# Layer 1 of a hybrid decoder trunk as one program, attention with stationary values and other lags

## What was changed

The five blocks become one, `layer1_stage`, in which each engine goes on to the next part as soon as its semaphores allow.

- The value products of layer 1's projection start once the first half of the tokens is turned, and go between the remaining groups of transposes (`turn_rows`, `project_values`).
- GpSimd stages block 0 after the split of tile 14 and block 1 beside the last tile; the scores of steps 0 and 1 stand between the two halves of the last tile.
- The three score products of two heads are issued in turn. Masked scores and probabilities lie in four slots (`PR`), instead of two each.
- Values are the stationary operand (128x64), the turned probabilities of four steps the moving one (512 columns), once for each half and key block (`values`). The result is already turned, so the transposes of the output and the division before them go. Instead `inverse_sums` spreads the inverse denominators by a product of a broadcast column with the identity, `scale_gate` multiplies the gate by them and `gate_output` by the output. The lags are 6 (inverse sums), 7 and 8 (values of the previous and the own key block).
- Copies of turned probabilities alternate between VectorE (even steps) and ScalarE (odd steps).
- The parts of the gated output are made by GpSimd; the first 45 of 48 output products of the first group of tokens stand amid the last steps of attention (`ahead`).
- Attention is written out, without loops on the chip.

The core of the diff, from the new function:

```diff
+    WH, WL = (sb(n, [P, 2, KT, P], FR, ctx=ctx) for n in ("WH", "WL"))
+    Q0 = sb("Q0", [P, 2, Q_TILES, P], FR, ctx=ctx)
+    KHL = sb("KHL", [P, 2, 2, 2, 2 * P], FR, ctx=ctx)
...
+    QH, QL, KH, KL = (Q0[:, 0], WH[:, 0]), (Q0[:, 1], WL[:, 0]), KHL[:, 0], KHL[:, 1]
+    WVH = Q0[:].rearrange("p u j q -> p (u j q)").rearrange("p (k c) -> p k c", k=KT)
...
+    QT, SG1, R = AR, VQ, AR
+    PR = QT[:, :, 0:2 * P].rearrange("p (u a) k -> p u a k", a=2)
...
+    PT = [b.rearrange("p a (b j q) -> p a b j q", b=2, j=HT) for b in (GV[:, 0:2, :], COSIN[:, :, :])]
+    OS = GV[:, 3, HB:T].rearrange("p (j q) -> p j q", j=HT)
...
+    def kept_by(t):
+        return t // 2 + 1
+
+    def keep_probs(t):
+        dst = PT[(t // HT) % 2][:, :, :, t % HT, :].rearrange("p a b q -> p (a b) q")
+        return dst, PS[4 + t % 2][:].rearrange("p (c q) -> p c q", c=4)
...
+            for k in range(2):
+                sp.wait_ge(parts, VALUES_SPLIT + 2 * (W1_TILES - 1 + k))
+                sp.dma_start(raw[k], wout1[:, k, :]).then_inc(w_in[k], 16)
+            for k in range(2, KT):
+                sp.wait_ge(s["wo_split"], 2 * k - 2)
+                sp.dma_start(raw[k % 2], wout1[:, k, :]).then_inc(w_in[k % 2], 16)
+            sp.wait_ge(s["staged"], 4 * NB)
+            sp.dma_start(BO, bout1).then_inc(s["rope_in"], 16)
+            sp.wait_ge(s["pv_done"], NB)
+            sp.dma_start(FN, fnorm).then_inc(s["rope_in"], 16)
+            sp.wait_ge(s["turned"], STEPS)
+            for t in range(TT):
+                sp.dma_start(R[:, t, :], h1_dram[:, t, :]).then_inc(row_in[t], 16)
             for t in range(TT):
                 sp.wait_ge(s["normed"], TT + t + 1)
...
+            def output_parts(t):
+                after(pool, "gated", 2 * t + 2)
+                after(pool, "done", t - 1)
+                slot = (t + 1) % 2
+                pool.tensor_copy(WH[:, slot], SG1[:, :, block_tokens(t)]).then_inc(s["high"], 1)
+                pool.wait_ge(s["high"], t + 1)
+                pool.tensor_tensor(WL[:, slot], SG1[:, :, block_tokens(t)], WH[:, slot].bitcast(F), ALU.subtract
+                                   ).then_inc(s["low"], 1)
+
...
+            for n in range(W1_TILES - 4, W1_TILES):
+                pool.wait_ge(w_in[n % 2], 16 * (W0_TURNS + n // 2 + 1))
+                pool.wait_ge(s["tile_done"], n - 1)
+                split_parts(pool, W1[:, n % 2], WH[:, n % 2], WL[:, n % 2], VALUES_SPLIT + 2 * n, parts)
+                if n == W1_TILES - 4:
+                    pool.wait_ge(s["chain"], 4 * (Q_TILES + 2))
+                    pool.wait_ge(s["v_done"], TT)
+                    stage(0)
+            pool.wait_ge(s["tile_done"], W1_TILES - 1)
+            stage(1)
+            pool.wait_ge(s["tile_done"], W1_TILES)
+            weights(0)
+            for n in range(2, NB):
+                after(pool, "s_prod", Q_TILES * (n - 1))
+                stage(n)
+                weights(n - 1)
+            weights(KT - 1)
+            output_parts(0)
+            pool.wait_ge(s["s_prod"], STEPS)
+            output_parts(1)
+            pool.wait_ge(s["rope_in"], 16 * 5)
+            bias(0)
+            bias(1)
+            for t in range(2, TT):
+                output_parts(t)
+                bias(t)
+
         @block.tensor
         def _(pe):
-            pe.wait_ge(split, 2 * KT)
+            def turn_rows(g):
...
+            def scores(g):
+                n, j = divmod(g, Q_TILES)
+                u = n % 2
+                if j == 0:
+                    pe.wait_ge(s["staged"], 4 * n + 4)
+                after(pe, "scored", g - 1)
+                for i, (q, k) in enumerate(((QH, KH), (QL, KH), (QH, KL))):
+                    for a in range(2):
+                        heads = slice(a * C, (a + 1) * C)
+                        last = pe.matmul(PS[2 * (j % 2) + a][:, 0:2 * P], q[u][heads, j, :], k[heads, u, j // HT, :],
+                                         start=(i == 0), stop=(i == 2))
+                last.then_inc(s["s_prod"], 1)
+
+            def turn_probs(t):
+                after(pe, "exped", t + 1)
+                if t >= 2:
+                    before = t - 2
+                    after(pe, "kept_dve" if on_dve(before) else "kept_act", kept_by(before))
+                for a in range(2):
+                    for b in range(2):
+                        last = pe.transpose(PS[4 + t % 2][:, (2 * a + b) * P:(2 * a + b + 1) * P],
+                                            PR[:, t % 4, a, b * P:(b + 1) * P], ident[:])
+                last.then_inc(s["turned"], 1)
+
+            def inverse_sums(half):
+                after(pe, "es_ready", half + 1)
+                after(pe, "scaled", half)
+                for j in range(HT):
+                    for a in range(2):
+                        h = 2 * (HT * (half % 2) + j) + a
+                        last = pe.matmul(PS[7][a * C:(a + 1) * C, j * P:(j + 1) * P], es[:, h:h + 1].to_broadcast([P, C]),
+                                         ident[:], start=True, stop=True)
+                last.then_inc(s["rd_done"], 1)
+
+            def values(half, b):
+                n, jj = divmod(half, 2)
+                if b == 0:
+                    after(pe, "kept_act", 2 * (half + 1))
+                    after(pe, "kept_dve", 2 * (half + 1))
+                    after(pe, "gated", half)
+                for a in range(2):
+                    kv = 2 * jj + a
+                    last = pe.matmul(PS[6][a * C:(a + 1) * C, :], V1[:, n + b, kv * C:(kv + 1) * C],
+                                     PT[half % 2][:, a, b].rearrange("p j q -> p (j q)"),
+                                     start=(b == 0), stop=(b == 1), skip_group_check=True)
+                if b == 1:
+                    last.then_inc(s["pv_done"], 1)
+
+            def output_product(t, i):
+                h, k = divmod(i, KT)
+                cols = slice(h * HB, (h + 1) * HB)
+                for m, (a, w) in enumerate(((WH, WOH), (WL, WOH), (WH, WOL))):
+                    last = pe.matmul(PS[2 * (t % 4) + h][:], a[:, (t + 1) % 2, k, :], w[:, k, cols],
+                                     start=(k == 0 and m == 0), stop=(k == KT - 1 and m == 2), skip_group_check=True)
+                if i == 2 * KT - 1:
+                    last.then_inc(s["done"], 1)
...
+            for g in range(KT):
+                turn_rows(g)
+            for g in range(KT, 2 * KT):
+                turn_rows(g)
+                if g % 2:
+                    project_values((g - KT) // 2)
+            for t in range(TT // 2, TT):
+                project_values(t)
...
+            for n in range(W1_TILES - 2, W1_TILES):
+                pe.wait_ge(parts, VALUES_SPLIT + 2 * n + 2)
+                pe.wait_ge(s["tile_kept"], n - 1)
+                tile_half(n % 2, 0)
+                if n == W1_TILES - 1:
+                    scores(0)
+                    scores(1)
+                tile_half(n % 2, 1).then_inc(s["tile_done"], 1)
+
+            ahead = 0
+            for g in range(2, STEPS + 5):
+                if g < STEPS:
+                    scores(g)
+                if g == 2:
+                    pe.wait_ge(s["tile_kept"], W1_TILES)
+                if g - 2 < STEPS:
+                    turn_probs(g - 2)
+                for part, lag in ((inverse_sums, 6), (lambda half: values(half, 0), 7), (lambda half: values(half, 1), 8)):
+                    half, at = divmod(g - lag, HT)
+                    if at == 0 and 0 <= half < HALVES:
+                        part(half)
+                if g >= STEPS:
+                    if ahead == 0:
+                        pe.wait_ge(s["wo_split"], 2 * KT)
+                        pe.wait_ge(s["low"], 1)
+                        pe.wait_ge(s["scored"], STEPS - 1)
+                    for i in range(ahead, ahead + 3):
+                        output_product(0, i)
+                    ahead += 3
...
+            for g in range(STEPS + 2):
+                t = g - 2
+                if 0 <= t and not on_dve(t):
+                    act.wait_ge(s["turned"], t + 1)
+                    after(act, "pv_done", t // HT - 1)
+                    dst, src = keep_probs(t)
+                    act.activation(dst, src, ACT.Copy).then_inc(s["kept_act"], 1)
+                if g < STEPS:
+                    j = g % Q_TILES
+                    act.wait_ge(s["scored"], g + 1)
+                    for a in range(2):
+                        h = 2 * j + a
+                        ins = act.activation(PR[:, g % 4, a, :], PR[:, g % 4, a, :], ACT.Exp, scale=-1.0,
+                                             bias=nm[:, h:h + 1], accum_out=rs[:, h:h + 1])
+                    ins.then_inc(s["exped"], 1)
+                    if j % HT == HT - 1:
+                        half, hs = g // HT, slice(2 * (j + 1 - HT), 2 * (j + 1))
+                        act.wait_ge(s["es_in"], half + 1)
+                        act.activation(es[:, hs], es[:, hs], ACT.Exp).then_inc(s["es_exp"], 1)
...
```

(38 more changed lines are left out.)

568 lines of the change are left out of this document (194 added, 374 removed).

## The computation

```python
def swa_mixer(h, w_in, b_in, sinks, w_out, b_out):
...
    proj = h @ w_in
    qkv = proj[..., :SWA_QKV] + b_in
    gate = proj[..., SWA_QKV:]
    q, k, v = jnp.split(qkv, [MIX1, MIX1 + SWA_KV], axis=-1)
    pos = jnp.arange(T)
    q = partial_rope(q.reshape(B, T, SWA_Q_HEADS, SWA_HEAD), pos)
    k = partial_rope(k.reshape(B, T, SWA_KV_HEADS, SWA_HEAD), pos)
    v = v.reshape(B, T, SWA_KV_HEADS, SWA_HEAD)
    o = banded_sink_attention(q, k, v, sinks).reshape(B, T, MIX1)
    o = o * jax.nn.silu(gate.astype(f32))
    return (o.astype(h.dtype) @ w_out + b_out).astype(h.dtype)
```

## Baseline

| | us |
|---|---|
| median of 3 runs | 1347.53 |
| lowest and highest run | 1318.09, 1354.32 |
| profiled execution, its own time | 1325.03 |
| its span, first to last instruction | 1323.2 |
| mean granted clock of TensorE in it | 0.943 |
| TensorE busy | 1214.6 (92%) |
| VectorE, ScalarE, GpSimd busy | 525.1, 372.3, 352.9 |

### Its profile

One profiled execution on the slowest core, in us unless ns is written; L12 is line 12 of the kernel. 1 busy time (PEld: TensorE's weight loads), 2 busy tenths in 40 slices (PEclk: granted clock), 3 DMA queues, 4 the chain that ended last, 5 costly groups with the idle time before them and its releaser, 6 DMA issues. The chain is left out here.

```text
span 1323.2 us, 33887 instructions
## 1 busy us (share of the span) xinstructions
PE 1214.6 (92%) x15048; PEld 958.4 (72%) x15048; DVE 525.1 (40%) x913; ACT 372.3 (28%) x827; POOL 352.9 (27%) x250
## 2 busy tenths in 40 slices
PE   3999999999986879999898996999999999999997
PEld 3777777888865666666565643888888878888786
DVE  5288885500002233233233230435530055888333
ACT  6243432401002222322332322201110043554221
POOL 2223323333312112222221121323333362550500
PEclk9999999999996878999899998999999956999999
DMA  4201013431304111111211113111111020012012
GB/s 181 80 32 49 32 32 116 124 111 48 111 21 174 36 52 43 41 55 43 67 27 28 35 33 101 39 64 48 48 48 48 0 69 28 17 34 108 32 48 80
DMA packets 50938, 78.83 MB, mean 60 GB/s; under 512 B 2544, under 2 KB 36096, under 8 KB 50432
## 3 DMA queue, kind: packets, MB, share of 16 engines
q1 hardware_dynamic: 50816, 76.98, 17.7%
HBM read 60.19 MB, written 16.78 MB: 58 GB/s over the span
## 5 line engine op out<-in xcount | busy, mean ns | idle before, releaser
L1510 PE MATMUL ps<-HNH,WH 128*128 128x512 f32 x896 | 354.2, 395 | 6.5 <-DVE WL L1575 3.5
L1510 PE MATMUL ps<-HNL,WH 128*128 128x512 f32 x896 | 350.7, 391 | 0.0
L1510 PE MATMUL ps<-HNH,WL 128*128 128x512 f32 x896 | 350.3, 391 | 0.0
L1510 PEld LDWEIGHTS ps<-HNH,WH 128*128 128x128 f32 x896 | 169.5, 189 | 44.7 <-issue 9.8
L1510 PEld LDWEIGHTS ps<-HNH,WL 128*128 128x128 f32 x896 | 169.4, 189 | 37.0 <-issue 1.9
L1510 PEld LDWEIGHTS ps<-HNL,WH 128*128 128x128 f32 x896 | 169.1, 189 | 35.4
L1871 ACT ACTIVATE GV<-GV,nm 128x256 f32<-128x256 f32 x128 | 64.0, 501 | 84.2 <-DVE nm L1892 83.9
L1831 PE MATMUL ps<-V,GV 128*128 (+1 forms) x512 | 76.3, 301 | 0.6 <-DVE GV L1905 0.5
L1094 PE MATMUL ps<-VQ,BK 128*128 128x512 f32 x128 | 69.9, 651 | 7.6 <-POOL BK L840 5.6
L1831 PEld LDWEIGHTS ps<-V,GV 128*128 128x128 f32 x512 | 74.1, 222 | 2.0 <-DVE GV L1905 0.9
L1892 DVE CUSTOM_DVE_ANT_0 GV<-ps,GV,nsink 128x256 f32<-128x256 f32 x128 | 56.6, 480 | 34.8 <-PE ps L1510 26.7
(11 more groups left out here) (264 smaller groups left out, 1879.0 us busy)
## 6 DMA issues: line engine op xcount, KB each, us to landing
GV<-in_w1t SPq DMA_DIRECT2D x18, 512.0 KB, 3.5
AR<-in_x SPq DMA_DIRECT2D x16, 512.0 KB, 5.7
WA<-in_w0t SPq DMA_DIRECT2D x16, 512.0 KB, 3.5
RAW<-in_w0t SPq DMA_DIRECT2D x8, 512.0 KB, 3.7
bk_dram<-BK SPq DMA_DIRECT2D x1, 4096.0 KB, 17.8
BKS<-bk_dram SPq DMA_DIRECT2D x8, 512.0 KB, 5.9
h_dram<-AR SPq DMA_DIRECT2D x8, 512.0 KB, 3.4
AR<-h_dram SPq DMA_DIRECT2D x8, 512.0 KB, 6.6
```

Of the source, the lines that this page charges most:

```text
L1510: last = pe.matmul(out, a, b, start=(k == 0 and i == 0), stop=(k == n - 1 and i == 2))
```

## Timing with the edit

The edit saved 2.8% of the run time.

| | before | after |
|---|---|---|
| runs beside one another, median (lowest to highest), us | 1335.8 (1318.09 to 1354.32) | 1283.36 (1282.32 to 1287.05) |
| profiled execution, us | 1325.03 | 1282.32 |
| its span, us | 1323.2 | 1280.5 |
| its mean granted clock | 0.943 | 0.961 |
| layer 1 in it, first norm transpose to end, us | 824.93 to 1323.2: 498.3 | 828.18 to 1280.5: 452.3 |

The ratio is 0.972, with a 95% interval of 0.967 to 0.977; it leaves out the runs of a kernel that lie over 1.5% above its fastest, and of the kernel before these are many. In the experiments the kernel before ran another 49 times, from 1310.99 us at a mean clock of 0.954 to 1356.91 at 0.919, median 1329.9. Against that median the changed kernel saves 47 us. The product of time and mean clock stays between 1239 and 1256 us in all 49, so the runs differ almost by the clock alone.

A forecast was written before the change was run, and what follows sets the result against it. TensorE was taken to bound the kernel, through its work, idle time at seams and clock. 1325.0 - 3.5 - 9.5 - 22.5 - 6.2 = 1283.3 us, plus 4 for scatter: 1287, range 1264 to 1330.

The forecast's parts named there:

- Seam of norm and values: Layer 1's norm transposes and value projection: values start about 833.2 instead of 838.8, end at 859.2 instead of 862.8; 3.6 us off.
- Projection tiles and the seam before attention: Tiles unchanged at 196.2 us plus 1.2 for two score steps; first attention transposes at 1060.2 instead of 1063.7, 3.5 off in all.
- Scores: Attention scores with the two heads interleaved: priced at nothing, since the heads overlap before the change.
- Half a block on TensorE: Four of attention's 64 steps: 7.15 us of TensorE work against 8.38, 7.5 with 0.35 for waits; ends 7.15 and 8.2.
- Value products: Attention values with 512 streamed columns: 1.7 us per half block with column halves overlapping, 3.4 as the upper end.
- VectorE and ScalarE: Their busy time per half block of attention: 6.1 and 5.7 us, both below TensorE's 7.15.
- The rival: Evacuation takes over in attention: maximum, copies and multiplications hold TensorE, a half stays at 8.2 us, about 1298; chance 0.11.
- Steps 2 to 63: Attention steps: 15.5 halves x 7.5 = 116.3 us against 125.8 of work before, 9.5 us off.
- Clock: Slow stretch in attention: 8 us at half clock costing 4, so 22.5 us off; ends 26.5 and 0.
- Tail: Last scores to last output product: 93.6 us against 99.8, 6.2 us off; 4 us after the last product stay.
- The 4 us for the scatter: Added to the sum of 1283.3 because the profiled execution before was 22.5 us below the median.
- it goes: Time other runs before lost beyond the profiled one: goes if it is attention's slow stretch, stays if it is layer 0.

The follow-up runs named there:

- values_after_transposes: Changed kernel with all 16 groups of norm transposes ahead of the projection's value products: layer 1 454.7 us against 452.3, median 1279.4 us.
- heads_in_a_row: Changed kernel with head 0's three score products issued before head 1's: layer 1 452.7 us against 452.3, median 1277.4 us.
- copies_on_vector: Changed kernel with all copies of turned probabilities on VectorE: layer 1 462.1 us against 452.3, median 1288.0 us.

## Looking back

### Why the prediction held

Whole time: 1287 predicted, 1283.4 measured. Its own sum is 41.7 us off layer 1; it was 46.0, and layer 0 happened to be 3.25 us longer in the profiled run. The mechanism held in its main parts; that the total comes so close is in part luck, as the terms show: 4.1 before attention (3.5 predicted), 21 for the clock (22.5), 15.7 for the steps (9.5), 5.0 for the tail (6.2).

- **Seam of norm and values**: 3.6 us predicted, 4.1 measured. The time at which the values start was right (8.1 us after the first transpose, predicted 8.3), and so was that of the tiles; the reason was not, and the number is luck. I gave the gain to the interleaving, which is worth 0.7; values_after_transposes gives 3.4 to the borders.
- **Projection tiles and the seam before attention**: as predicted. The staging of block 1 lies beside the last tile, and transposes start 3.9 us after the last tile (predicted 3.5). Taking that cover away cost 2.4 us of layer 1; I had put it at 5.1.
- **Scores**: nothing, shown by heads_in_a_row.
- **Half a block on TensorE**: 7.15 us without waits, 7.5 with 0.35 for waits; measured 7.6. Two errors cancel. I had charged one change of shape for each part, and there are more: before, the value products behind the transposes had the transposes' own shape, and now another shape always follows, so that four transposes last 0.59 us ahead of a part (1109.96 to 1110.55) and 0.58 ahead of scores (1114.26 to 1114.84) instead of 0.49, four times per half; and each part takes 1.01 or 1.02 instead of 0.97. That makes 7.6. And the waits aren't there: TensorE is full. The Trainium skill (TensorEngine Tiling (Array Packing), section Key Properties) says that a change of the tiling mode drains TensorE; the trace agrees, with some 0.1 us at each.
- **Value products**: 1.7 us per half for overlapping halves, 3.4 for none: measured 2 x 1.01 = 2.0 and 2 x 1.86 = 3.7, both with changes of shape.
- **VectorE and ScalarE**: 6.1 and 5.7 us predicted; 94.01 and 80.25 us of 112.0 are 6.4 and 5.4 per half of 7.6. The rival stood nearer than I had it: 0.69 us more copies per second step, or the parts in one step, and TensorE waits. The Trainium skill (TensorEngine Tiling (Array Packing), section PSUM Bottleneck) warns of this; in copies_on_vector TensorE waited 6.8 us for VectorE.
- **Steps 2 to 63**: 9.5 us predicted, 15.7 measured, 128.74 - 113.05 with the clock kept up. Three things were mis-sized. The 53.1 us at half clock held some 29.6 us of work and not 26.5 (a step takes 3.59 us there, 2.00 at full clock), 3 us more. From the first transposes to those behind the last scores it is 61 steps, 15.25 halves and not 15.5, 2 us; and steps 2 to 5 hold neither inverse sums nor values, 3 us. A half that is 0.1 us longer takes 1.5 of them back.
- **Clock**: 8 us at half clock for 4 predicted, 6.8 us measured, costing 2.4; before, it cost 23.6 and not 26.5. 21 us off instead of 22.5. My reason, that the wide products bring the clock back, isn't what the trace has: it was back at 1068.69, during scores and transposes, before the first inverse sums (1070.42) and values.
- **Tail**: 93.6 us predicted from the last scores to the last output product, 94.8 measured; 5.0 off, predicted 6.2. I had counted two groups of transposes behind the last scores, and there are three (1178.33, 1179.93, 1183.71). Some 1.5 of the 5.0 us are the clock again: in the kernel before it was at 0.50 from 1226.7 to 1230.2. What follows the last product is 7.4 us in both kernels, not 4, which cancels.
- **The 4 us for the scatter**: the profiled run was 1.0 below the median. The scatter of the kernel before was the clock in attention, the half that I called "it goes"; with the low stretch short, the changed kernel's four runs lie within 5 us.

### What to carry to other kernels

Where a full TensorE runs at half its clock for long, look at the idle microseconds ahead of that stretch: ten products that nobody reads were worth 19 us of the median here. Don't price such a stretch at half of its length without a row at either clock: here 53.1 us cost 23.6. Make the smaller operand stationary and stream 512 columns on both column halves, and spread the extra parts over the steps, so that each hides a part of the latency that the next step waits for; put into one step they cost 6.7 us here. Where a kernel's runs scatter by 3%, compare time x clock before comparing times.

### What the runs showed of the hardware beyond that

- The granted clock can stay at 0.50 for 79.8 us with TensorE busy for all of it, and be 0.99 afterwards with the same kinds of instructions.
- Half the granted clock made a step of attention 1.8 times as long in the kernel before (3.59 us against 2.00) and 1.7 times in the changed one (1.96 against 1.14), not twice.
- Four 128x128 transposes take 0.49 us when products of their own shape follow, and 0.58 or 0.59 when another shape does.
- Eight 64-column float32 products (sixteen records) on each column half take 1.83 us where one of 512 columns takes 1.01 for the same columns, side by side in both cases.
- Two 64-row score products overlap whether the heads are issued in turn or one after the other.
- Copies among exponentials on ScalarE caused no table load; the one load (1.28 us) is at the seam.
